# A hybrid attention layer on eight cores: compression layer 1 in whole fp32 column halves, gate sums on ScalarE and GpSimd, thirteen load slots

## What was changed

- `w1` pieces are no longer split. `compress1` takes the landed piece and the unsplit blocks as whole fp32: per 256 columns of the piece one matmul with 64 block columns (32 x 2 groups, zero-padded), whose output goes alternately to the rows 0 to 63 and 64 to 127. Four matmuls a piece instead of eight. The existing `fold` adds the two row halves. `blocks_split`, `fold_b` and some tiles go; `bt` is cleared at the start.
- The remainders of V[1], V[2] and V[3] are made on POOL instead of DVE; V[0] stays.
- A gate piece is scaled in place by ACT (`gate_scale`, piece 0 directly into `gacc`) and added by POOL (`gate_sums`); DVE has no part in it but the last bias row.
- The constants are loaded as 48 rows (the last 14 zero) instead of 34; `crow` and `bgate` as 16 pieces of their one row. `gbw` is loaded after the first K piece instead of early, `xo` after the last `asc` piece instead of the last `p1` piece, `bgate` at the end of the stream.
- NRAW is 13.

The diff, with declarations and renamed views left out:

```diff
-BW = 4 * N_CMP
+BW = 2 * CW
...
+CONST_ROWS = 48
 PC = 1024
-NRAW = 12
+NRAW = 13
...
-SPLIT = [u for u in STREAM if u[0] in ("p1", "ka", "w1", "va")]
+SPLIT = [u for u in STREAM if u[0] in ("p1", "ka", "va")]
 SPLIT_NO = {u: n for n, u in enumerate(SPLIT)}
-KA, W1, VA = ([n for n, u in enumerate(SPLIT) if u[0] == kind] for kind in ("ka", "w1", "va"))
+KA, VA = ([n for n, u in enumerate(SPLIT) if u[0] == kind] for kind in ("ka", "va"))
...
 def lo_on_pool(n):
 
-    return SPLIT[n][0] == "w1"
+    return n in VA[1:]
...
-        with nc.sbuf_tensor("after_c", [P, 8 * BW], F32R) as after_c:
-            pass
...
-        bt = sb("bt", 16 * BW, F32R)
+        bt = sb("bt", 2 * 16 * BW)
...
                 eng.wait_ge(gate_used, m + 1)
+            elif kind == "w1":
+                eng.wait_ge(w1_used, m + 1)
             elif kind in ("q", "z"):
...
+            sp.dma_start(c_row.rearrange("p (a b) -> p a b", a=16), crow.rearrange("(a b) -> a b", a=16)[None])\
+                .then_inc(c_in, 16)
             for n in range(after_q):
                 load(n)
-                if n == PLACE["p1", 1]:
+                if n == PLACE["asc", KT - 1]:
+                    sp.dma_start(xo, xo_in).then_inc(own_in, 16)
+                if n == PLACE["ka", 0]:
                     sp.dma_start(gbw, gbw_in).then_inc(gbw_sem, 16)
-                if n == PLACE["p1", KT - 1]:
-                    sp.dma_start(xo, xo_in).then_inc(own_in, 16)
                 if n == 13:
 
                     sp.wait_ge(row_set, 1)
@@ -402,10 +394,10 @@
                 load(n)
                 if n == PLACE["w1", 1]:
                     sp.dma_start(w2[:, :], w2_in).then_inc(w2_loaded, 16)
-                if n == PLACE["z", 0]:
-                    piece_used(sp, W1[3])
-                    sp.dma_start(bg_row, bgate).then_inc(bg_in, 16)
-
+
+            sp.wait_ge(w1_used, 8)
+            sp.dma_start(bg_row.rearrange("p (a b) -> p a b", a=16), bgate.rearrange("p (a b) -> p a b", a=16))\
+                .then_inc(bg_in, 16)
             sp.wait_ge(lg_set, 8)
             sp.wait_ge(tc_set, 1)
             sp.dma_start(xres, xres_in).then_inc(res_in, 16)
...
-            nc.gpsimd.memset(fold_b[:, :], 0.0).then_inc(pool_step, 1)
-            for m in range(2):
-                pool.wait_ge(pool_step, step + 1 + m)
-                nc.gpsimd.affine_select(out=fold_b[:, :], in_=fold_b[:, :], compare_op=ALU.not_equal, fill=1.0,
-                                        base=-2 * N_CMP * m, pattern=[[-1, 2 * N_CMP]], channel_multiplier=1)\
-                    .then_inc(pool_step, 1)
             nc.gpsimd.memset(qd_hi[:, :].bitcast(F32), 0.0).then_inc(consts_set, 1)
             nc.gpsimd.memset(qd_lo[:, :].bitcast(F32), 0.0).then_inc(consts_set, 1)
-            nc.gpsimd.memset(hs[:, :], 0.0).then_inc(consts_set, 1)
+            nc.gpsimd.memset(bt[:, :], 0.0).then_inc(consts_set, 1)
             nc.gpsimd.memset(tc[:, :], BIG).then_inc(consts_set, 1)
 
...
@@ -461,45 +447,38 @@
                 pool.wait_ge(hf_set, k + 1)
                 nc.gpsimd.tensor_tensor(hlv[:, k, :], h_full[:, SEQ * (k % 2):SEQ * (k % 2) + SEQ],
                                         hhv[:, k, :].bitcast(F32), ALU.subtract).then_inc(hl_set, 1)
-            def blocks_split(v):
-
-                pool.wait_ge(bt_set, v + 1)
-                for k in range(0, 16, 8):
-                    src = BTF[:, v, k:k + 8, :]
-                    dst = block_cols(v, k, 8).rearrange("p (k l n) -> p k l n", k=8, l=2)
-                    nc.gpsimd.tensor_copy(dst[:, :, 0, :], src).then_inc(btc_set, 1)
-                    pool.wait_ge(btc_set, 2 * v + k // 8 + 1)
-                    ins = nc.gpsimd.tensor_tensor(dst[:, :, 1, :], src, dst[:, :, 0, :].bitcast(F32), ALU.subtract)
-                ins.then_inc(bts_set, 1)
-
             def bias_copy(late):
                 pool.wait_ge(t_in, 32 * late + 32)
                 dst, src = lower_rows(1, late)
                 nc.gpsimd.tensor_copy(dst, src).then_inc(t_pool, 1)
                 pool.wait_ge(t_pool, late + 1)
 
-            blocks_split(0)
-            pool.wait_ge(bts_set, 1)
+            def gate_sums(m):
+
+                pool.wait_ge(gate_scaled, m)
+                pool.wait_ge(gate_used, m)
+                nc.gpsimd.tensor_tensor(gacc[:, :], slot(PLACE["gate", m]), gacc[:, :], ALU.add).then_inc(gate_used, 1)
+
+            pool.wait_ge(hl_set, KT)
             bias_copy(0)
-            split_lo(W1[0])
-            split_lo(W1[1])
+            split_lo(VA[1])
 
             pool.wait_ge(t_act, 1)
             pool.wait_ge(consts_set, 7)
             nc.gpsimd.tensor_copy(TC[:, :, 0:N_CMP], T[:, 0:R_B, CMP_LEN - 1:SEQ:CMP_STRIDE]).then_inc(tc_set, 1)
-            split_lo(W1[2])
-            blocks_split(1)
-            for n in W1[3:6]:
-                split_lo(n)
-            lo_wait(pool, W1[5])
+            split_lo(VA[2])
+            gate_sums(1)
+            gate_sums(2)
+            split_lo(VA[3])
+            lo_wait(pool, VA[3])
             bias_copy(1)
-            for n in W1[6:]:
-                split_lo(n)
+            for m in range(3, KT):
+                gate_sums(m)
 
...
-            act.dma_start(pt[0:N_B + 2, 0:TROW + 16], consts).then_inc(small_in, 16)
+            act.dma_start(pt[0:CONST_ROWS, 0:TROW + 16], consts).then_inc(small_in, 16)
 
...
 
+            def gate_scale(m):
+
+                src = landed(act, ("gate", m))
+                if m:
+                    nc.scalar.activation(src, src, ACT.Copy, scale=c_col[:, m:m + 1]).then_inc(gate_scaled, 1)
+                else:
+
+                    act.wait_ge(ada_set, 2 * KT)
+                    nc.scalar.activation(gacc[:, :], src, ACT.Copy, scale=c_col[:, 0:1]).then_inc(gate_used, 1)
+
             def hidden_rows():
 
-                act.wait_ge(w1_done, 1)
-                nc.scalar.activation(hid_rows, bank(HID_BANK)[0:BW, :], ACT.Copy).then_inc(hid_set, 1)
+                act.wait_ge(w1_used, 8)
+                nc.scalar.activation(hid_rows, bank(HID_BANK), ACT.Copy).then_inc(hid_set, 1)
 
             def hidden_tanh():
...
-                nc.scalar.activation(he, bank(HT_BANK, 0, 8 * N_CMP), ACT.Tanh, scale=0.5).then_inc(he_set, 1)
+                nc.scalar.activation(he, bank(HT_BANK, 0, 4 * BW), ACT.Tanh, scale=0.5).then_inc(he_set, 1)
 
             def scaled(dst, src, k):
                 return nc.scalar.activation(dst, src, ACT.Identity, bias=ss[:, k:k + 1], scale=ss[:, 8 + k:9 + k])
...
             bias_copy(0)
-            split_hi(W1[0])
-            split_hi(W1[1])
-
-            hi_at = {0: (VA[1],), 1: (W1[2], W1[3]), 2: (VA[2],), 3: (W1[4], W1[5]), 4: (VA[3],), 5: (W1[6], W1[7])}
+            hi_at = {0: (VA[1],), 2: (VA[2],), 4: (VA[3],)}
...
                     split_hi(n)
+                for m in {2: (0,), 3: (1,), 4: (2,), 5: (3, 4), 6: (5,), 7: (6,), 8: (7,)}.get(i, ()):
+                    gate_scale(m)
                 if i == 1:
...
+                dve.wait_ge(consts_set, 7)
...
                             .to_broadcast([HD, 16, N_CMP])
-                        ins = nc.vector.tensor_tensor(BTF[HD * par:HD * (par + 1), v, :, N_CMP * g:N_CMP * (g + 1)],
+                        ins = nc.vector.tensor_tensor(BT[HD * par:HD * (par + 1), v, :, CW * g:CW * g + N_CMP],
...
-            def gate_sums(m):
-
-                src = landed(dve, ("gate", m))
-                if m == 0:
-
-                    piece_used(dve, W1[1])
-                    nc.vector.tensor_scalar(gacc[:, :], src, c_col[:, 0:1], None, ALU.mult).then_inc(gate_used, 1)
-                else:
-                    dve.wait_ge(gate_used, m)
-                    nc.vector.scalar_tensor_tensor(out=gacc[:, :], in0=src, scalar=c_col[:, m:m + 1], in1=gacc[:, :],
-                                                   op0=ALU.mult, op1=ALU.add).then_inc(gate_used, 1)
-
-            lo_at = {0: (VA[1],), 2: (VA[2],), 4: (VA[3],)}
             for i in range(NU):
                 logits(i)
                 if i >= 1:
@@ -821,10 +794,6 @@
                     dve.wait_ge(kch_set, 1)
                     dve.wait_ge(vc_set, 1)
                     low(kc_lo[:, :], bank(C2_BANK, 0, CW), kc_hi[:, :], 0.5).then_inc(kcl_set, 1)
-                for n in lo_at.get(i, ()):
-                    split_lo(n)
-                for m in {2: (0,), 3: (1,), 4: (2, 3), 5: (4,), 6: (5, 6), 8: (7,)}.get(i, ()):
-                    gate_sums(m)
                 if i < 7:
                     evac(i - 2)
             normalise(NU - 1)
...
 
-                n = W1[m]
-                ready(n)
+                w = landed(pe, ("w1", m))
                 v, c = m // 4, m % 4
-                pe.wait_ge(bts_set, v + 1)
+                pe.wait_ge(bt_set, v + 1)
                 if m == 0:
 
                     pe.wait_ge(gb_exp, 1)
-                dst = bank(HID_BANK, CMP_HID * v, CMP_HID)[0:BW, :]
                 for k in range(4):
```

(25 more changed lines are left out.)

25 lines of the change are left out of this document (8 added, 17 removed).

## The computation

```python
shift, scl, gate = jnp.split(c @ w_ada + b_ada, 3, axis=-1)
h = x * (1 + scl[:, None]) + shift[:, None]
qa, ka, va, za, qb, kvb, gb, zb = jnp.split(h @ w_in, IN_OFFSETS, axis=-1)
o_a = dilated_attention(heads(qa, H_A) * qscale, heads(ka, H_A), heads(va, H_A), rel_bias[:, :H_A].T)
kc = compress(k_c, cmp_pe[0], cmp_w1[0], cmp_w2[0])
vc = compress(v_c, cmp_pe[1], cmp_w1[1], cmp_w2[1])
o_b = nsa_attention(q_b, kc, vc, k_s, v_s, k_w, v_w, jax.nn.sigmoid(gb), tbl_b)
y = jnp.concatenate([o_a * jax.nn.silu(za), o_b * jax.nn.silu(zb)], axis=-1) @ w_out
return layer_norm(ALPHA * x + (1 + gate[:, None]) * y, ln_g, ln_b)
```

## Where the time went without the edit

| | |
|---|---|
| three runs | 172.32 us median, 171.54 to 172.73 |
| profiled execution, slowest core (core 5) | span 169.8 us from the first to the last instruction |
| what lies around its span | not listed; 2.5 us against the median of the runs |
| spans of the eight cores | 165.4 to 169.8 us |
| busy: PE, DVE, ACT, POOL | 153.6, 101.5, 65.9, 49.5 us |
| DMA | 41.77 MB, mean 246 GB/s |

### Its profile

How to read it: one execution, slowest core, us unless ns; L and a number is a source line. 1 busy time by engine, 2 the same in 40 slices (tenths; PEclk the granted TensorE clock), 3 DMA queues, 4 the chain that set the end, 5 groups by cost and what they waited for, 6 DMA issues and landing times.

```text
span 169.8 us, 2380 instructions; the slowest of 8 cores (165.4 to 169.8 us)
## 1 busy us (share of the span) xinstructions
PE 153.6 (90%) x880; PEld 114.3 (67%) x880; DVE 101.5 (60%) x165; ACT 65.9 (39%) x102; POOL 49.5 (29%) x49
## 2 busy tenths in 40 slices
PE   6996989999999799999999992999996999999950
PEld 4555868888888578734788872889884645566730
DVE  0067567776682669650539489519999931483084
ACT  3205255335541572121890916130856411135200
POOL 6603031133202200704059599950560000000000
PEclk9999999999999999999999997599999999999995
DMA  5999999996999999991099999991999986810001
GB/s 49 283 255 280 319 322 383 317 312 269 374 264 331 307 343 339 312 274 29 0 294 314 316 299 317 307 374 31 335 377 287 346 284 215 263 52 4 0 0 62
DMA packets 13220, 41.77 MB, mean 246 GB/s; under 512 B 1636, under 2 KB 2148, under 8 KB 13208
## 3 DMA queue, kind: packets, MB, share of 16 engines
q1 hardware_dynamic: 12452, 40.39, 73.3%
q10 hardware_dynamic: 756, 1.22, 2.9%
HBM read 41.31 MB, written 0.30 MB: 245 GB/s over the span
## 4 chain that ended last, share of the span: by engine, by line
PE 59%; DMA 14%; DVE 11%; issue 7%; SPq 4%; ACT 3%; DVEq 0%; ACTq 0%
PE ps L926 12%; PE ps L972 9%; DMA tb<-in_stream 8%; PE ps L889 7%; PE ps L891 6%; PE ps L890 6%; DMA raw<-in_stream 5%; PE ps L922 5%; DVE c_bc L804 4%; PE ps L1204 3%; SPq L385 3%; PE ps L1045 3%; PE ps L1101 2%; ACT w_hi L507 2%; PE ps L1062 2%
## 5 line engine op out<-in xcount | busy, mean ns | idle before, releaser
L651 DVE TENSOR_TENSOR raw_lo<-raw,w_hi 128x1024 fp32r<-128x1024 f32 x10 | 15.8, 1582 | 16.5 <-ACT w_hi L507 16.4
L456 POOL TENSOR_TENSOR raw_lo<-raw,w_hi 128x1024 fp32r<-128x1024 f32 x8 | 20.3, 2559 | 17.2 <-ACT w_hi L507 17.2
L462 POOL TENSOR_TENSOR h_lo<-h_full,h_hi 128x512 fp32r<-128x512 f32 x8 | 10.4, 1294 | 42.2 <-ACT h_full L567 42.2
L521 ACT ACTIVATE lg<-lg,small 128x512 f32<-128x512 f32 x12 | 8.7, 722 | 29.4 <-DVE small L753 29.4
L507 ACT ACTIVATE w_hi<-raw 128x1024 fp32r<-128x1024 f32 x18 | 18.6, 1052 | 2.6 <-DMA raw<-in_stream 2.5
L972 PE MATMUL ps<-raw,ho 128*64 128x512 f32 x64 | 15.4, 603 | 0.0
L926 PE MATMUL ps<-h_hi,w_hi 128*128 128x512 f32 x48 | 13.6, 423 | 0.0
L804 DVE SCALAR_TENSOR_TENSOR c_bc<-raw,cols,c_bc 128x1024 f32<-128x1024 f32 x7 | 13.2, 1887 | 0.2
L889 PE MATMUL ps<-w_hi,h_hi 128*128 128x512 f32 x32 | 13.3, 416 | 0.0
L926 PE MATMUL ps<-h_lo,w_hi 128*128 128x512 f32 x48 | 13.2, 393 | 0.0
L891 PE MATMUL ps<-w_hi,h_lo 128*128 128x512 f32 x32 | 13.0, 406 | 0.0
(11 more groups left out here) (194 smaller groups left out, 318.2 us busy)
## 6 DMA issues: line engine op xcount, KB each, us to landing
raw<-in_stream SPq DMA_DIRECT2D x62, 512.0 KB, 8.3
before_kt<-in_stream SPq DMA_DIRECT2D x5, 512.0 KB, 10.6
tb<-in_stream SPq DMA_DIRECT2D x3, 512.0 KB, 15.4
raw<-in_stream SPq DMA_DIRECT2D x6, 256.0 KB, 12.6
tb<-bias_rows ACTq DMA_DIRECT2D x4, 272.0 KB, 8.8
before_kt<-in_stream SPq DMA_DIRECT2D x1, 256.0 KB, 10.7
tb<-in_stream SPq DMA_DIRECT2D x1, 256.0 KB, 13.3
lg<-in_xo SPq DMA_DIRECT2D x1, 256.0 KB, 6.6
```

What stands on the lines that cost most here:

```text
L456: nc.gpsimd.tensor_tensor(part(1, n), src, part(0, n).bitcast(F32), ALU.subtract).then_inc(lo_pool, 1)
L462: nc.gpsimd.tensor_tensor(hlv[:, k, :], h_full[:, SEQ * (k % 2):SEQ * (k % 2) + SEQ], hhv[:, k, :].bitcast(F32), ALU.subtract).then_inc(hl ...
L651: nc.vector.tensor_tensor(part(1, n), src, part(0, n).bitcast(F32), ALU.subtract).then_inc(lo_dve, 1)
```

## Measured

New time over old: 0.9705, so faster.

The changed kernel takes **167.44 us** (median of 4 runs, lowest 166.54) against 172.17 for the kernel before beside it: ratio **0.9705**, 95% interval 0.9653 to 0.9756. The forecast was 164.4, range 161.0 to 168.8. The sign and the range hold; of the forecast gain of 7.9 us only 4.7 came between the medians, 5.1 by the ratio. The profiled execution took 166.58 us, span 164.8 on core 6. Core 5, on which the sum was made, came down from 169.8 to 162.4; the sum had said 161.9.

What follows compares the result with a forecast made beforehand. It took TensorE (PE), 59% of the chain, as the bound, through its waits and slow clock. Terms 3.54 + 2.7 + 0.95 + 1.56 + 1.4 - 1.1 - 1.1 = 7.9 us; 172.3 - 7.9 = 164.4 us, range 161.0 to 168.8.

Steps and rivals of the forecast that it cites:

- rival (1): The start does not move, core 5 being slow through neighbours' reads; 1.4 and 1.56 us missing, 167.4 us; chance 0.15.
- Start, 1.4 + 1.56 forecast: First projection: small loads and 13 slots gain 1.4 us before the first two k steps, 1.56 at the last.
- At k=7 the reason: Last k step: the thirteenth slot and later xo loads save 2.2 us of DMA time, covering the 1.56 us wait.
- W1[3]'s wait and the slow stretch, 3.54 + 2.7: Attention units, compression layer 1 unsplit: PE's wait for POOL's remainder goes, 3.54 us, and the low-clock matmuls behind it, 2.7.
- Compression groups, -1.1: Units 3, 5 and 7 each lose 0.39 us on PE, unit 1 wins about 0.1; loss 1.1 us.
- The skeleton 1.01 + 0.59 + 1.01: Compression part of a unit on PE: group 1.01 us, transposes 0.59, second group 1.01; with 0.09 to enter, 2.70.
- V[3]'s wait, -1.1: Unit 6: PE newly waits for V[3]'s remainder, which stands behind gate sum 2 on POOL; loss 1.1 us.
- Unit 8, +0.95: PE's 1.45 us wait for DVE's evacuation shrinks as gate sums leave DVE; 0.5 returned, gain 0.95 us.
- rival (4): POOL and DVE block each other, delaying transposes: 174.2 us, chance 0.05; against it, PE has work between score and transpose.

Runs made afterwards that it cites:

- start only: The kernel before with only the small loads spread and moved as in the change, 12 slots: ratio 0.9929 to the kernel before, 172.11 us.
- V[3] first: The changed kernel with V[3]'s remainder and the second bias copy ahead of gate sum 2 on GpSimd: ratio 0.9544 to the kernel before, 165.47 us.
- e9: The changed kernel itself, run again on the third chip: ratio 0.9691 to the kernel before, 166.59 us.
- e10: V[3] first, run again on the third chip: ratio 0.9586 to the kernel before, 164.48 us.

## Afterwards

### Why the prediction held its sign and missed its size

**The step that failed is the first one of the sum: it took the waits of core 5, the slowest core of one execution, for waits of the kernel, and subtracted them from the time of the slowest core.** In that execution core 5 lay 2.3 us above the mean core (169.8 against 167.5): it began unit 0 1.5 us later than the mean and spent 0.9 more in the units. Taking core 5's waits away brought core 5 to 162.4 and the mean core to 162.3, both near the forecast span of 161.9. On core 5 itself the sum almost came out: 2.4 us at the start (2.96 forecast), 5.4 in the units (4.99), 0.4 lost at the end. Part of that is luck: of the 2.4 the mean core got 1.2, and core 5, drawn late before, was near the mean after (unit 0 at 81.19 against 80.93). And the slowest of eight lay 2.5 above the mean again, now core 6. Core 5 is no slow core: in eleven executions of the kernel before on the third chip its span runs from 164.2 to 170.8 us, 167.7 in the mean, where the mean of all cores is 167.4. In the six executions of the changed kernel on the third chip the slowest was core 0, 5, 1, 5, 1 and 5 (163.8 to 165.6), while the mean stayed at 162.0 to 162.4. This is rival (1)'s doubt, "core 5 is slow through what its neighbours read", and its 167.4 is where the time came out, though its mechanism, a start that does not move, is wrong: the start did move. What makes a core late, its neighbours' reads or something else, no run here shows.

By the terms of the sum, mean of the eight cores from the stage table:

- **Start, 1.4 + 1.56 forecast:** 0.50 + 0.36 by k=1, 0.46 lost from k=1 to k=6, 0.64 + 0.16 at and behind k=7, together 1.2. This is the term that was mis-sized most. Measured in time, the start's edits gave 1.2 us on the old kernel (start only) and 3.6 on the kernel with V[3] first, but 1.7 and 2.1 in the mean of the cores. So most of the difference lies in how far the slowest core stands above the mean: with V[3] first the new start took that distance from 3.3 to 2.0 us, on the old kernel it went from 2.5 to 2.8. At k=7 the reason was half wrong: the early small loads cost there, the slot little. With the new start k=6 to k=7 took 5.98 and 6.23 us in the two traces with 12 slots at full clock, 5.59 to 6.03 in the five with 13.
- **W1[3]'s wait and the slow stretch, 3.54 + 2.7:** gone, and clock 1.00, as forecast. Units 3 and 4 took 16.08 us on core 5 and take 10.13: 5.95, and 0.40 of the new group in unit 3 on top, 6.35 against 6.24. The mean core had 15.20 there, so to it the step was worth 5.5.
- **Compression groups, -1.1:** units 3, 5 and 7 take 0.40 more, unit 1 0.30 less (forecast 0.39 and 0.1): -0.9. The skeleton 1.01 + 0.59 + 1.01 stands in the trace as 2.62 us to the next score.
- **V[3]'s wait, -1.1:** the mechanism was right to the instruction. Unit 6 is 7.96 us in the mean, 1.2 above 6.75, but up to 8.6 (core 6) and 8.9 (e9) where the piece also lands late, which the sum did not have. In time it cost 1.8 us, 1.3 in the mean of the cores.
- **Unit 8, +0.95:** 1.35 came (4.75 to 3.40 on core 5). GpSimd's sums do slow VectorE's normalising, to 1.98 us once on core 6, and TensorE did not wait for it: for the changed kernel rival (4) is out, as its own sentence against it said. With V[3] first, where the gate sums stand closer together, a little of it is left: unit 8 took 3.72 us in the mean and 4.0 on three cores, against 3.43, and there TensorE waited for VectorE's evacuation (second row, core 6 of e10).

```profile
122.11 1.98 DVE L764 TENSOR_SCALAR lg<-lg,small 128x512 f32<-128x512 f32 x1
```

```profile
122.31 0.63 PE L1013 MATMUL ps<-ident,lg 128*128 128x128 f32 x4 [0.61 <-DVE pt L771]
```

- **Not in the sum: 0.4 us at the end.** From the last unit to the end every kernel with the change takes 23.7 us in the mean, those without 23.3. It sits in one place, VectorE behind the last TensorE product; core 5 before, core 6 after:

```profile
164.89 0.36 PE L1223 MATMUL ps<-small,dif 128*128 128x1 f32 x2
```

```profile
165.36 0.16 DVE L873 TENSOR_SCALAR lnst<-ps 128x3 f32<-128x3 f32 x1 [0.21 <-PE ps L1223]
```

```profile
159.33 0.36 PE L1189 MATMUL ps<-small,dif 128*128 128x1 f32 x2
```

```profile
160.17 0.16 DVE L842 TENSOR_SCALAR lnst<-ps 128x3 f32<-128x3 f32 x1 [0.59 <-PE ps L1189]
```

The instructions are the same; 0.47 us from start to start have become 0.84. The cause stays open.

On the third chip, in means of the cores: forecast 7.9; came 5.2, as 1.5 at the start (unit 0 at 80.55 against 82.05, each the mean span there less the later stages of a profiled execution; for the kernel before that execution is the one of the rows), 4.1 in the units and -0.4 at the end.
